# Attention over query tiles in an interleaved order, with two selection masks built inside it

## The chip, the cores and the metric

The kernel runs on one core of a Trainium2 chip. The metric is the device time in microseconds (us), the median of several runs. Before the change it is 3635.0 us (three runs, 3634.97 to 3648.03). The engines of the core are called PE (matrix products; its weight loads are listed apart as PEld), DVE (vector), ACT (activation functions), POOL and SP; DMA moves data.

## The reference

Two layers (DEPTH = 2) of a streaming encoder. 1024 new frames with 16 learned meta tokens in front, and 32 frames of a running stream with 128 cached keys, go through the same weights: 1072 tokens. What matters here is the attention of each layer: an indexer scores every admissible key, each query keeps its top k keys, and 8 query heads attend over them with 2 key heads.

```python
SEQ, DEC_SEQ, PAST_LEN, CHUNK, N_META, HEAD_DIM = 1024, 32, 128, 64, 16, 64
N_HEADS, N_KV_HEADS, IDX_HEADS, TOPK_MAX = 8, 2, 4, 256

def dsa_attend(q, qi, wi, q_chunk, k, v, ki, key_chunk, topk):
    s = jnp.einsum('bqhd,bld->bqhl', qi.astype(f32), ki.astype(f32)) * (IDX_DIM ** -0.5)
    score = jnp.einsum('bqh,bqhl->bql', wi.astype(f32), jax.nn.relu(s))
    adm = key_chunk[None, :] <= q_chunk[:, None]
    score = jnp.where(adm[None], score, -jnp.inf)
    _, idx = lax.top_k(score, topk)
    valid = key_chunk[idx] <= q_chunk[None, :, None]
    ...
    logits = jnp.einsum('bqhgd,bqkhd->bqhgk', q.astype(f32), kg.astype(f32)) * (HEAD_DIM ** -0.5)
    logits = jnp.where(valid[:, :, None, None, :], logits, -jnp.inf)
    p = jax.nn.softmax(logits, axis=-1)
    o = jnp.einsum('bqhgk,bqkhd->bqhgd', p, vg.astype(f32))
```

Around it stand a combined input projection, a gated convolution, gates, output projections and a squared-ReLU MLP, all in float32.

## The kernel before

Every engine has its own program, written out in order; semaphores tie them together. No scheduler decides anything. Each layer runs in stages: norm, input projection and indexer scores, convolution and gate products on PE while DVE searches the k-th largest score of every row bit by bit (L1510), masks (L1534), attention, merge, output projection, MLP.

The queries are in nine tiles. Tiles 0 to 7 have 128 rows each, and tile t sees its first 16 + 128 (t + 1) keys (EXT: 144, 272, 400, 528, 656, 784, 912, 1040). Tile 8, the special one, holds the 16 meta tokens and the 32 frames of the running stream: 48 rows, 176 keys. The list ORDER (L40) has the special tile first, then 0 to 7; before the change attention follows it. A tile has two key heads, so there are 18 pairs of a tile and a key head, counted i = 0 to 17; a pair has four query heads g.

A mask of a tile (L1534 to L1557, on DVE, for all tiles but 0) takes four steps: a count of the scores above the k-th and the places that equal it (L1538, L1540), a running rank of these (L1542, L1550), which of them are kept (L1552, L1554), and a factor (L1556). It reads the indexer scores SC and the row SB, and writes MB. PE starts attention only when all masks stand (the wait on topk_step, L644), and when ACT has loaded the keys KS and the first queries QS (L1028 to L1031).

Attention is a pipeline over the pairs. PE computes logits (L668) for pair i + 2, transposes the probabilities (L685) and multiplies them with V (L697) for pair i, key tile by key tile. DVE adds the mask and takes the row's least value (mask_row, L1585) for pair i + 2, copies the output of pair i - 1 from PSUM (outputs, L1606), takes the low part of that of pair i - 2 (L1613), and scales the probabilities (normalise, L1594 and L1596) for pair i + 1. ACT takes exponentials (L1043) for pair i + 1 and copies the transposed probabilities (L830). PE's transposition of a pair waits for the four scalings (p_ready, L684), and its logits wait for the mask two units back (masked, L660), since logits have two buffers in PSUM. The loops that set this order are:

```python
for i in range(NGRP + 1):                      # DVE, L1622
    for g in range(-1, GROUP):
        if (i + 2, g) in ROW_NO:
            mask_row(i + 2, g)
        if g == 0 and i:
            outputs(i - 1)
        if g == 2 and i > 1:
            o_lo_part(i - 2)
        if g >= 0 and i + 1 < NGRP:
            normalise(i + 1, g)
```

On PE (L706 to L713) each key tile of pair i brings first the logits of pair i + 2 that belong to it (query head g beside key tile g, the rest beside the last one), then the transposition of the next key tile, then the values. V (L192) holds, for each of ten key tiles and each key head, 64 columns of values and 64 columns of ones (L1353); the probabilities are in PA for two of three pairs and in PB, which lies over SC, for the third.

Of the kernel before, what the change touches and what calls it, by code (L numbers as in the profile page):

```python
# [102 lines left out]
ROW_UNITS = [(i, g) for i in range(NGRP) for g in range(0 if EXT[ORDER[i // NKV]] <= 1024 else -1, GROUP)]  # L103
# [17 lines left out]
def build(nc, d):  # L121
    ctx = ExitStack()
    with ctx:
# [90 lines left out]
        RANK = at("RANK", [P, EXT[7]], F32, r_q + 10 * 256 * 4)  # L214
# [74 lines left out]
        v_put, v_ones = sem("v_put"), sem("v_ones")  # L289
# [149 lines left out]
        def _(pe):  # L439
# [90 lines left out]
            for l in range(DEPTH):  # L530
# [297 lines left out]
        def _(act):  # L828
# [49 lines left out]
            for l in range(DEPTH):  # L878
# [48 lines left out]
                def put_v(n):  # L927
# [883 lines left out]
```

## Time and profile before

| what | value |
|---|---|
| median of the runs | 3635.0 us |
| profiled execution, whole | 3638.66 us |
| its span, first to last instruction | 3636.9 us |
| PE, PEld, DVE, ACT, POOL busy | 92%, 88%, 53%, 20%, 31% |
| mean granted TensorE clock | 0.954 of 2.4 GHz |
| chain that ended last, by engine | PE 68%, DVE 25%, issue 3%, ACT 3% |
| attention's logits to its last values, layer 0 | 609.7 to 811.0 us |
| the same, layer 1 | 2418.3 to 2623.1 us |

Times of instructions are in us from the start of the span, or in ns where a mean is given. A line number such as L668 is one of the kernel before. PE's products are pipelined, and their ends are modelled, so the distance between two starts says more than a duration. The granted clock is 1.00 at 2.4 GHz and 0.50 at 1.2 GHz; a value in between is a mean over a stretch that had both.

### The profile page before, as it was taken

Reading aid. Unit: us, or ns where it says so; the run is one execution under the profiler, and the core shown is the slowest. Engines: PE = TensorE matmul, PEld = TensorE weight load, DVE = VectorE, ACT = ScalarE, POOL = GpSimd, SP = SyncE. Lnnn points to the kernel's source line nnn. Section 1 sums busy time; section 2 is a strip of 40 time slices with the busy share of each in tenths; the row PEclk is TensorE's granted clock in tenths of the full one; section 3 lists DMA queues with packets and bytes.
Section 4 is the critical chain, followed back from the end, with each engine's and each line's share of the span. In section 5 each row is a group of like instructions: output and inputs, shape, how many; then the busy total and the mean of one; then the engine's idle time right before and its main releaser. Section 6 shows DMA issues by size and latency. Waiting matters only on the chain.

```text
span 3636.9 us, 49174 instructions
## 1 busy us (share of the span) xinstructions
PE 3357.8 (92%) x19604; PEld 3186.5 (88%) x19604; DVE 1926.7 (53%) x3186; ACT 740.8 (20%) x1255; POOL 1137.6 (31%) x483
## 2 busy tenths in 40 slices
PE   3989997999999999999749899969999999999996
PEld 2989996669989999999739899956699899999996
DVE  4239998645563332424472499976455623333244
ACT  2330112550330010101123301125513201001010
POOL 6013332004423443434350133310043243443341
PEclk8989997999999999999869899979999999999998
DMA  4111222003221111112121112220032211111121
GB/s 168 48 52 47 69 90 101 24 27 116 101 72 46 42 45 46 46 41 95 36 91 54 52 47 77 88 94 24 25 119 95 78 41 47 46 41 46 46 89 60
DMA packets 84981, 234.27 MB, mean 64 GB/s; under 512 B 12688, under 2 KB 37616, under 8 KB 83824
## 3 DMA queue, kind: packets, MB, share of 16 engines
q1 hardware_dynamic: 33552, 122.57, 10.1%
q10 hardware_dynamic: 51296, 109.88, 8.3%
q8 instruction: 90, 1.47, 0.2%
q14 instruction: 43, 0.35, 0.0%
HBM read 176.37 MB, written 56.05 MB: 64 GB/s over the span
## 4 chain that ended last, share of the span: by engine, by line
PE 68%; DVE 25%; issue 3%; ACT 3%; ACTq 1%; POOL 1%; DMA 0%; DVEq 0%; SPq 0%; POOLq 0%
PE PS L451 45%; DVE PASS L1496 12%; PE PS L550 5%; PE PS L697 4%; PE PS L460 4%; PE PS L668 3%; PE PS L685 2%; PE PS L580 2%; DVE TC L1516 1%; DVE HN L1250 1%; DVE TC L1511 1%; DVE H L1260 1%; PE PS L564 1%; DVE RANK L1550 1%; DVE X L1250 1%
## 5 line engine op out<-in xcount | busy, mean ns | idle before, releaser
L451 PE MATMUL PS<-H,W 128*128 128x358 f32 x8352 | 1380.9, 327 | 4.6 <-ACT SQ L1173 2.5
L451 PEld LDWEIGHTS PS<-H,W 128*128 128x128 f32 x8352 | 1376.8, 189 | 5.8 <-ACT SQ L1173 3.1
L373 POOL TENSOR_TENSOR W<-RAW,ones 128x1024 fp32r<-128x1024 f32 x202 | 389.7, 1929 | 2352.0 <-PE PS L451 1783.1
L451 PE MATMUL PS<-A,W 128*128 128x358 f32 x5760 | 950.0, 327 | 0.0
L451 PEld LDWEIGHTS PS<-A,W 128*128 128x128 f32 x5760 | 948.4, 189 | 1.5 <-issue 1.5
L375 POOL TENSOR_TENSOR W<-RAW,W 128x1024 fp32r<-128x1024 f32 x202 | 562.9, 2787 | 15.8
L1496 DVE TENSOR_SCALAR_CACHE_REDUCE PASS<-SC,TC,CST 48x176 bf16<-48x176 f32 x496 | 408.7, 882 | 2.2
L1697 DVE TENSOR_TENSOR X<-X,PS 128x1074 f32 (+1 forms) x48 | 61.1, 1274 | 440.6 <-PE PS L451 440.6
L550 PE MATMUL PS<-WQ,H 128*128 128x364 f32 (+1 forms) x1296 | 237.9, 339 | 49.7 <-DVE H L1260 19.4
L550 PEld LDWEIGHTS PS<-WQ,H 128*128 128x128 f32 (+1 forms) x1296 | 211.7, 184 | 65.1 <-issue 36.4
L1682 DVE TENSOR_TENSOR SQ<-SQ,RS 128x1074 f32<-128x1074 f32 x64 | 123.3, 1927 | 267.9 <-ACT SQ L1173 249.7
L1173 ACT ACTIVATE SQ<-PS 128x1074 f32<-128x1074 f32 x64 | 68.3, 1067 | 799.1 <-PE PS L451 795.8
L668 PEld LDWEIGHTS PS<-KS,QS 128*128 128x128 f32 (+1 forms) x704 | 116.7, 208 | 113.6 <-issue 100.1
L668 PE MATMUL PS<-KS,QS 128*128 128x16 f32 (+6 forms) x704 | 169.6, 372 | 44.7 <-DVE MB L1556 43.5
L1684 DVE TENSOR_TENSOR SQ<-SQ 128x1074 f32<-128x1074 f32 x64 | 198.3, 3099 | 2.2
L697 PE MATMUL PS<-PT,V 128*128 128x512 f32 (+3 forms) x368 | 196.6, 618 | 0.3
L460 PE MATMUL PS<-H,WR 128*128 128x358 f32 x1008 | 170.6, 330 | 0.0
L460 PEld LDWEIGHTS PS<-H,WR 128*128 128x128 f32 x1008 | 167.6, 191 | 0.0
L830 ACT ACTIVATE PT<-PS 128x512 f32<-128x512 f32 (+3 forms) x184 | 107.3, 583 | 180.4 <-PE PS L685 180.3
L830 ACT ACTIVATE A<-SQ 128x1074 f32 (+1 forms) x64 | 70.6, 1103 | 344.2 <-DVE SQ L1684 344.2
L1687 DVE TENSOR_TENSOR A<-SQ,A 128x1074 f32 x64 | 85.7, 1339 | 96.8 <-ACT A L830 96.8
L1695 DVE COPY X<-PS 128x1074 f32 x16 | 20.4, 1276 | 153.5 <-PE PS L451 153.5
(160 smaller groups left out, 2637.5 us busy)
## 6 DMA issues: line engine op xcount, KB each, us to landing
RAW<-in_w_slab SPq DMA_DIRECT2D x216, 512.0 KB, 3.4
gates<-GS ACTq DMA_DIRECT2D x32, 537.0 KB, 2.9
RAW<-in_w_qkv SPq DMA_DIRECT2D x16, 546.0 KB, 3.7
x_keep<-X ACTq DMA_DIRECT2D x16, 537.0 KB, 5.2
GA<-gates ACTq DMA_DIRECT2D x16, 537.0 KB, 3.7
GB<-gates ACTq DMA_DIRECT2D x16, 537.0 KB, 4.5
XT<-x_keep ACTq DMA_DIRECT2D x6, 1432.0 KB, 7.0
x_keep<-X ACTq DMA_DIRECT2D x6, 1432.0 KB, 5.9
```

What stands on the lines that cost most here:

```text
L373: g_.tensor_tensor(hi, raw, one, ALU.mult).then_inc(hi_split, 1)
L375: g_.tensor_tensor(lo, raw, hi.bitcast(F32), ALU.subtract).then_inc(raw_split, 1)
L451: mm = nc.tensor.matmul(PS[:, b0 + c, 0:CW], W[:, s, w, k, :], act[:, a, k, c * CW:(c + 1) * CW], start=(first and w == 0 and a == 0), sto ...
L460: mm = nc.tensor.matmul(PS[:, bank_, 0:CW], w[:, h, k, :], act[:, a, k, c * CW:(c + 1) * CW], start=(k == first and h == 0 and a == 0), st ...
L550: last = nc.tensor.matmul(PS[0:m, b, 0:QG], H[:, a, k, t * P:t * P + m], WQ[:, w, k, b * QG:(b + 1) * QG], start=(k == 0 and w == 0 and a ...
L668: last = nc.tensor.matmul(flat[0:m, c0 + dst:c0 + dst + w], QS[:, a % 3, GROUP * kv + q, 0:m], KS[:, 2 * kv + x, key:key + w], start=(x == ...
L697: nc.tensor.matmul(PS[:, 6 + kv, 0:GROUP * m], V[0:w, vt, kv, :], PT[0:w, u % 3, 0:GROUP * m], start=(kt == 0), stop=(kt == len(key_tiles( ...
L830: return nc.scalar.activation(out, in_, ACT.Copy)
L1496: did(V_.tensor_scalar(PASS[0:m, SC_OFF[t]:SC_OFF[t] + EXT[t]], row(t), at_least, cst["negk"][0:m, c:c + 1], op, ALU.add, accum_out=CNT[0: ...
L1682: V_.tensor_tensor(SQ[:, s, :], SQ[:, s, :], RS[:, :], ALU.mult).then_inc(up_scaled, 1)
L1684: V_.tensor_tensor(SQ[:, s, :], SQ[:, s, :], SQ[:, s, :], ALU.mult).then_inc(up_sq, 1)
L1687: V_.tensor_tensor(A[:, 1, jj, :].rearrange("p a n -> p (a n)"), SQ[:, s, :], A[:, 0, jj, :].bitcast(F32).rearrange("p a n -> p (a n)"), A ...
```

## The change

Attention's nine tiles follow a new list, TURN: 3, special, 4, 0, 5, 1, 6, 2, 7. ORDER still serves the projection and the indexer. The masks of the last two tiles (RANKED[-2] is tile 6, RANKED[-1] tile 7) are no longer built ahead of attention; their four steps, now functions of their own, stand at g == 1 of DVE's loop, at i = 2 to 5 for tile 6 and at i = 8 to 11 for tile 7. PE no longer waits for the masks; it waits for the keys in three parts instead of two. V of both key heads makes one stationary of 128 columns, without ones; the output of key head 1 then comes out in PSUM's rows 64 to 127. RANK moves to the room that V leaves, and PB is packed by the tile's own length, so that scores of tiles 6 and 7 outlive it.

```diff
+TURN = [3, SPECIAL, 4, 0, 5, 1, 6, 2, 7]
...
         def prob(i, g):
-            return PA[:, i % 3 * GROUP + g, :] if i % 3 < 2 else PB[:, g, :]
-        V = at("V", [P, 10, NKV, P], F32, r_q)
+            e = EXT[TURN[i // NKV]]
+            return PA[:, i % 3 * GROUP + g, :] if i % 3 < 2 else PB[:, g * e:(g + 1) * e]
+        V = at("V", [P, 10, NKV * HD], F32, r_q)
...
-                pe.wait_ge(v_ones, l + 1)
                 pe.wait_ge(past_in, (l + 1) * 32)
-                pe.wait_ge(mask0, (l + 1) * 2)
-                pe.wait_ge(topk_step, (l + 1) * N_TOPK)
...
-                        if a < 2:
-                            pe.wait_ge(ks_in[a], (l + 1) * 16)
+                        if a == 0:
+                            pe.wait_ge(ks_in[0], (l + 1) * 16)
+                            pe.wait_ge(ks_in[1], (l + 1) * 16)
+                        if a == 2:
+                            pe.wait_ge(ks_in[2], (l + 1) * 16)
...
-                    nc.tensor.matmul(PS[:, 6 + kv, 0:GROUP * m], V[0:w, vt, kv, :],
+                    nc.tensor.matmul(PS[:, 6 + kv, 0:GROUP * m], V[0:w, vt, :],
...
-                for i, cols in enumerate((slice(META0, NKEY), slice(0, META0))):
+                q_load(0)
+                for i, cols in enumerate((slice(META0, NKEY), slice(0, 4 * P), slice(4 * P, META0))):
                     act.dma_start(KS[:, :, cols].bitcast(F32), d["ks_keep"][:, :, cols]).then_inc(ks_in[i], 16)
-                    q_load(i)
-                q_load(2)
+                    if i:
+                        q_load(i)
...
-                V_.memset(V[:, :, :, HD:P], 1.0).then_inc(v_ones, 1)
...
+                def mask_count(t):
+
+                    m, e, c, mask, eq, _ = mask_views(t)
                     kth = TC[0:m, c:c + 1].bitcast(F32)
                     did(V_.tensor_scalar(mask, row(t), kth, cst["negk"][0:m, c:c + 1], ALU.is_gt, ALU.add,
                                          accum_out=CNT[0:m, c:c + 1]))
                     did(V_.tensor_scalar(eq, row(t), kth, None, ALU.is_equal))
                     settled()
...
+                for t in RANKED[:-2]:
+                    mask_count(t)
+                    mask_rank(t)
+                    mask_keep(t)
+                    mask_big(t)
...
-                        o = PS[0:HD, 6 + kv, 0:GROUP * m].rearrange("p (g o m) -> p g o m", o=2, m=m)
+                        o = PS[kv * HD:(kv + 1) * HD, 6 + kv, 0:GROUP * m].rearrange("p (g o m) -> p g o m", o=2, m=m)
...
                         if g == 0 and i:
                             outputs(i - 1)
+                        if g == 1 and 2 <= i < 6:
+                            (mask_count, mask_rank, mask_keep, mask_big)[i - 2](RANKED[-2])
+                        if g == 1 and 8 <= i < 12:
+                            (mask_count, mask_rank, mask_keep, mask_big)[i - 8](RANKED[-1])
```

Where the instructions stand. On DVE, at the end of the masks, before the change (ISA on L1585 is the mask added to logits with the row's least value; MB is a mask, A the later operand whose edge is cleared):

```order
L1554 SCALAR_TENSOR_TENSOR MB<-MB,SB 128x912
L1556 TENSOR_SCALAR MB<-MB 128x912
L1538 TENSOR_SCALAR MB,CNT<-SC,TC,CST 128x1040
L1540 TENSOR_SCALAR SB<-SC,TC 128x1040
L1542 TENSOR_SCALAR NEED<-CNT 128x1
L1550 SCALAR_TENSOR_TENSOR RANK<-SB 128x1040
L1552 SCALAR_TENSOR_TENSOR SB<-RANK,NEED,SB 128x1040
L1554 SCALAR_TENSOR_TENSOR MB<-MB,SB 128x1040
L1556 TENSOR_SCALAR MB<-MB 128x1040
L1563 MEMSET A 128x2x4x2
L1585 ISA PA,LEAST<-PS,MB 48x176
```

and in the change:

```order
L1575 TENSOR_SCALAR MB<-MB 128x656
L1545 TENSOR_SCALAR MB,CNT<-SC,TC,CST 128x784
L1547 TENSOR_SCALAR SB<-SC,TC 128x784
L1553 TENSOR_SCALAR NEED<-CNT 128x1
L1561 SCALAR_TENSOR_TENSOR RANK<-SB 128x784
L1567 SCALAR_TENSOR_TENSOR SB<-RANK,NEED,SB 128x784
L1569 SCALAR_TENSOR_TENSOR MB<-MB,SB 128x784
L1575 TENSOR_SCALAR MB<-MB 128x784
L1586 MEMSET A 128x2x4x2
L1608 ISA PA,LEAST<-PS,MB 128x528
```

The masks end with tile 5 (784 columns), and the first logits that DVE masks are those of tile 3 (528) and no longer of the special tile (48x176).

On DVE, the round i = 3 in the change, in which the special tile's key head 1 has its values, tile 4 (656 columns) is masked and scaled, and the rank of tile 6 (912 columns) is made (COPY takes the special tile's output out of PSUM):

```order
L1608 ISA PB,LEAST<-PS,MB 128x656
L1608 ISA LEAST 128x1
L1629 COPY O_71<-PS 64x2x48 x2
L1617 RECIPROCAL RDEN<-DEN 128x1
L1619 TENSOR_SCALAR PA<-PA,RDEN 128x656
L1608 ISA PB,LEAST<-PS,MB 128x656
L1608 ISA LEAST 128x1
L1553 TENSOR_SCALAR NEED<-CNT 128x1
L1561 SCALAR_TENSOR_TENSOR RANK<-SB 128x912
L1617 RECIPROCAL RDEN<-DEN 128x1
L1619 TENSOR_SCALAR PA<-PA,RDEN 128x656
L1608 ISA PB,LEAST<-PS,MB 128x656
```

The two rows of the rank stand between a mask and the scaling that PE's transposition waits for.

On ACT, the loads ahead of attention before (ks_keep and qs_keep are in DRAM):

```order
L1014 DMA gates<-GS 128x1074
...
L1029 DMA KS<-ks_keep 128x4x176
L1025 DMA QS<-qs_keep 128x8x48
L1029 DMA KS<-ks_keep 128x4x1024
L1025 DMA QS<-qs_keep 128x1024 x2
```

and in the change:

```order
L1017 DMA gates<-GS 128x1074
...
L1028 DMA QS<-qs_keep 128x1024
L1033 DMA KS<-ks_keep 128x4x176
L1033 DMA KS<-ks_keep 128x4x512
L1028 DMA QS<-qs_keep 128x8x48
L1033 DMA KS<-ks_keep 128x4x512
L1028 DMA QS<-qs_keep 128x1024
```

The first logits now need the first three of these loads; the keys of 2 MB come in two halves.

## Rows read from the trace of the kernel before

**Rows 1.** The line of the logits, L668: what ended PE's idle time (us, times)

```profile
  DVE MB L1556: 43.5, 2
```

**Rows 2.** Stretches: us, busy time (instructions) of PE, PEld, DVE, ACT, POOL, clock, DMA share, GB/s

```profile
589.70:609.70 20.00, 0.01 (x1) 0.00 (x1) 19.32 (x20) 2.35 (x2) 4.84 (x2) 0.60 0.69 239
592.00:600.00 8.00, 0.00 (x0) 0.00 (x0) 7.86 (x8) 1.28 (x1) 2.77 (x1) 0.61 1.01 311
614.30:640.30 26.00, 23.98 (x111) 18.47 (x112) 13.52 (x69) 10.90 (x42) 0.00 (x0) 0.67 0.11 33
640.30:681.00 40.70, 35.95 (x167) 24.06 (x165) 23.12 (x81) 19.28 (x50) 0.00 (x0) 0.92 0.07 20
703.00:785.00 82.00, 82.00 (x398) 54.23 (x397) 52.33 (x131) 50.39 (x96) 0.00 (x0) 1.00 0.04 14
2394.80:2418.30 23.50, 0.04 (x2) 0.03 (x1) 22.73 (x25) 2.35 (x2) 4.44 (x2) 0.60 0.58 203
```

**Rows 3.** Instructions in time, DVE, 595 to 609.6 us: start, us, engine, line, operation

```profile
595.03 1.22 DVE L1538 TENSOR_SCALAR_CACHE_REDUCE MB<-SC,TC,CST 128x912 bf16<-128x912 f32 x1
...
596.90 0.15 DVE L1542 TENSOR_SCALAR NEED<-CNT 128x1 f32<-128x1 f32 x1
...
599.05 1.17 DVE L1552 SCALAR_TENSOR_TENSOR SB<-RANK,NEED,SB 128x912 f32<-128x912 f32 x1
...
601.83 1.36 DVE L1538 TENSOR_SCALAR_CACHE_REDUCE MB<-SC,TC,CST 128x1040 bf16<-128x1040 f32 x1
...
609.44 0.07 DVE L1563 MEMSET A<- 128x16 f32 x1
```

**Rows 4.** Instructions in time, ACT's queue, 590 to 600 us

```profile
592.91 0.76 ACTq L1029 DMA_DIRECT2D KS<-ks_keep  x1
```

**Rows 5.** DMA issues, 591 to 594.6 us: size, us to landing

```profile
KS<-ks_keep ACTq DMA_DIRECT2D x1, 2048.0 KB, 11.1
```

**Rows 6.** Instructions in time, the joint of two pairs at 682 us

```profile
681.97 0.49 DVE L1596 TENSOR_SCALAR PB<-PB,RDEN 128x528 f32<-128x528 f32 x1
...
682.78 1.12 PE L697 MATMUL PS<-PT,V 16*128 16x512 f32 x2
...
683.83 1.11 PE L668 MATMUL PS<-KS,QS 128*128 128x16 f32 x6
...
684.78 0.62 PE L685 MATMUL PS<-CST,PB 128*128 128x128 f32 x4
684.98 0.84 DVE L1585 CUSTOM_DVE_ANT_0 PA<-PS,MB 128x656 f32<-128x656 f32 x1 [2.52 <-PE PS L668]
```

**Rows 7.** Groups by form, DVE, 609 to 812 us: count, busy us, mean ns, idle before

```profile
L1606 DVE COPY O<-PS 64x256 f32<-64x256 f32 x32 | 13.3, 415 | 20.0 <-PE PS L697 19.5
...
L1585 DVE CUSTOM_DVE_ANT_0 PB<-PS,MB,TAIL 128x1024 f32<-128x1024 f32 x4 | 5.1, 1279 | 0.6 <-PE PS L668 0.6
...
L1585 DVE CUSTOM_DVE_ANT_0 PB<-PS,MB 128x656 f32<-128x656 f32 x4 | 3.4, 839 | 3.3 <-PE PS L668 3.3
...
L1596 DVE TENSOR_SCALAR PA<-PA,RDEN 128x1040 f32<-128x1040 f32 x4 | 3.0, 761 | 0.1
...
L1596 DVE TENSOR_SCALAR PA<-PA,RDEN 128x656 f32<-128x656 f32 x4 | 2.2, 562 | 0.1
```

**Rows 8.** Instructions in time, PE, 750 to 790 us: tile 6

```profile
754.16 0.60 PE L685 MATMUL PS<-CST,PB 128*128 128x128 f32 x4
...
765.63 0.60 PE L685 MATMUL PS<-CST,PB 128*128 128x128 f32 x4
...
766.93 0.60 PE L685 MATMUL PS<-CST,PB 128*128 128x128 f32 x4
...
769.53 0.60 PE L685 MATMUL PS<-CST,PA 128*128 128x128 f32 x4
```

**Rows 9.** Instructions in time, 51 to 53 us: before the first norm is applied

```profile
51.69 1.12 DVE L1353 MEMSET V<- 128x1280 f32 x1 [3.07 <-PE PS L520]
52.31 0.21 ACT L830 ACTIVATE RS<-PS 128x50 f32<-128x50 f32 x1
```

More of the change, by code:

```diff
@@ L102 @@
 NGRP = 9 * NKV
-ROW_UNITS = [(i, g) for i in range(NGRP) for g in range(0 if EXT[ORDER[i // NKV]] <= 1024 else -1, GROUP)]
+ROW_UNITS = [(i, g) for i in range(NGRP) for g in range(0 if EXT[TURN[i // NKV]] <= 1024 else -1, GROUP)]
 ROW_NO = {u: k for k, u in enumerate(ROW_UNITS)}
@@ L213, in build @@
         assert SC_COLS * 2 <= 2 * NKEY * 4
-        RANK = at("RANK", [P, EXT[7]], F32, r_q + 10 * 256 * 4)
+        RANK = at("RANK", [P, EXT[7]], F32, r_q + 10 * NKV * HD * 4)
+        assert 10 * NKV * HD + EXT[7] <= 10 * 256
         PT = at("PT", [P, 3, 512], F32, r_q + 10 * 256 * 4)
@@ L288, in build @@
         cache_out = sem("cache_out")
-        v_put, v_ones = sem("v_put"), sem("v_ones")
+        v_put = sem("v_put")
         turned, turned_out = sem("turned"), sem("turned_out")
@@ L324, in build @@
         N_TOPK = 8 + 11 + 11 * BITS + 1 + 8 * 7 + 1
-        STEPS = [(a, kv, kt) for a in range(9) for kv in range(NKV) for kt in range(len(key_tiles(ORDER[a])))]
+        STEPS = [(a, kv, kt) for a in range(9) for kv in range(NKV) for kt in range(len(key_tiles(TURN[a])))]
         NU = len(STEPS)
@@ L676, in turn_p @@
                     a, kv, kt = STEPS[u]
-                    t, i = ORDER[a], NKV * a + kv
+                    t, i = TURN[a], NKV * a + kv
                     m = ROWS[t]
@@ L690, in values @@
                     a, kv, kt = STEPS[u]
-                    t = ORDER[a]
+                    t = TURN[a]
                     m = ROWS[t]
@@ L931, in put_v @@
                     act.wait_ge(sb_copied, nn + 1)
-                    copy(V[0:m, t, :, 0:HD], SB[0:m, C_V:C_IW].rearrange("p (v c) -> p v c", v=NKV))\
+                    copy(V[0:m, t, :], SB[0:m, C_V:C_IW])\
                         .then_inc(v_put, 1)
@@ L1049, in _ @@
                 for u, (a, kv, kt) in enumerate(STEPS):
-                    t, now = ORDER[a], NKV * a + kv
+                    t, now = TURN[a], NKV * a + kv
                     m, w, n = ROWS[t], key_tiles(t)[kt][2], len(key_tiles(t))
@@ L1533, in _, with mask_views @@
                 V_.memset(MB[0:CHUNK, MB_OFF[0] + N_META + CHUNK:MB_OFF[0] + EXT[0]], -BIG).then_inc(mask0, 1)
-                for c, t in enumerate(RANKED):
-                    m, e = ROWS[t], EXT[t]
-                    mask, eq, rank = MB[0:m, MB_OFF[t]:MB_OFF[t] + e], SB[0:m, 0:e], RANK[0:m, 0:e]
+                def mask_views(t):
+                    m, e, c = ROWS[t], EXT[t], RANKED.index(t)
+                    return m, e, c, MB[0:m, MB_OFF[t]:MB_OFF[t] + e], SB[0:m, 0:e], RANK[0:m, 0:e]
+                def mask_count(t):
+                    m, e, c, mask, eq, _ = mask_views(t)
                     kth = TC[0:m, c:c + 1].bitcast(F32)
@@ L1541, in _, with mask_rank @@
                     settled()
+                def mask_rank(t):
+                    m, e, c, _, eq, rank = mask_views(t)
                     did(V_.tensor_scalar(NEED[0:m, c:c + 1], CNT[0:m, c:c + 1], -1.0, None, ALU.mult))
@@ L1551, in _, with mask_keep @@
                     settled()
+                def mask_keep(t):
+                    m, e, c, mask, eq, rank = mask_views(t)
                     did(V_.scalar_tensor_tensor(eq, rank, NEED[0:m, c:c + 1], eq, ALU.is_le, ALU.mult))
@@ L1555, in _, with mask_big @@
                     settled()
+                def mask_big(t):
+                    mask = mask_views(t)[3]
                     did(V_.tensor_scalar(mask, mask, BIG, None, ALU.mult))
                     settled()
-                assert k_[0] == N_TOPK, (k_[0], N_TOPK)
+                for t in RANKED[:-2]:
[3 more added lines that the diff above has]
+                    mask_big(t)
                 dve.wait_ge(gates_stored[0], (l + 1) * 8 * 16 + 16)
@@ L1599, in outputs @@
                     a, kv = divmod(i, NKV)
-                    m = ROWS[ORDER[a]]
+                    m = ROWS[TURN[a]]
                     dve.wait_ge(pv_done, l * NU + ENDS[i])
@@ L1632, in _ @@
                 o_lo_part(9 * NKV - 1)
+                assert k_[0] == N_TOPK, (k_[0], N_TOPK)
                 with dve.Fori(0, NMERGE // 2) as g:
```

24 lines of the change are left out of this document (12 added, 12 removed).

## The prediction

> **What bounds the kernel now.** I read the page first, then the waits of PE, the stretches of one layer, and last single instructions at the joints. PE is busy 92% of the span, so only time in which PE stands idle or runs slowly can be won. The layer has two such places that the change touches. The first is the gap between the last gate product and the first attention score (logit): PE waits for DVE's last mask, 43.5 us in both layers [rows 1], and the stretch shows it as 20.0 us and 23.5 us with DVE busy throughout [rows 2]. The second is attention itself. Its end is all PE: from 703 to 785 us PE is busy 82.0 of 82.0 us at clock 1.00, with DVE at 64% [rows 2]. Its start is not: in the stretch of the special tile and tile 0 the mean clock is 0.67, that is some 17 us of 26 at 1.2 GHz, and in that of tiles 1 and 2 PE is idle for 4.7 of 40.7 us and the clock is 0.92 [rows 2]. The reader is to see that the small tiles are slow and the large ones are not.
>
> Why small tiles are slow shows at a joint between two pairs (a pair is one tile and one key head; 18 per layer, numbered i from 0). DVE's fourth scaling for the next pair starts at 681.97 and ends at 682.46; only then can PE do the last transposition, the values of the old pair (682.78) and the first logits of the pair two ahead (683.83), and only then DVE's next round starts with a mask at 684.98 [rows 6]. So one round of DVE and this handoff of 2.5 us follow each other, whatever the other engines do. A pair takes the longer of PE's work in it and 2.5 us plus DVE's round. For large tiles PE's work is longer; for small ones DVE's round is.
>
> **The change part by part.** The sums are made against the profiled execution: span 3636.9 us, 3638.66 us with what lies around it, 3.66 us above the median of 3635.0. The difference is applied to the median.
>
> Start. Two masks leave the path before attention: tile 6 from 595.03 and tile 7 up to 609.44, 14.4 us [rows 3]. What is late next is the keys. PE now needs the first half of them (1 MB), the short piece and tile 3's queries. The old whole load of 2 MB was issued at 592.91 and landed after 11.1 us, at 604.0 [rows 4, 5]. Until 600.0 the queues moved 8 us x 311 GB/s = 2.5 MB [rows 2]; now the gate store (0.54 MB), the queries (0.5), the short keys (0.35), the half (1.0) and some of a weight slab stand ahead of the first logit, about 2.5 MB too: 600.4. Bounds: 597.5 if the weight slab stays out of the way, 604 if the half lands no sooner than the whole. Layer 0 starts 609.7 - 600.4 = 9.3 us earlier; in layer 1 the gap was 3.5 us longer [rows 2], so 12.8 us.
>
> Prologue. Before, the first transpositions came 4.6 us after the first logit (609.7 to 614.3), because the first tile had 48 rows and 176 columns. Now eight rows of tile 3 come first, each with two 496-column and four 16-column products. A comparable row of six products took 0.95 us at 2.4 GHz (683.83 to 684.78, four products of its own tile being shorter [rows 6]). PE has been idle by then and the clock is at 0.60 in the mean over the gap, thus at 1.2 GHz at its end [rows 2]. I take 1.65 us a row, between 0.95 and twice that and nearer to the double. 8 x 1.65 + 0.8 for the last mask + 0.6 for one scaling = 14.6, so +10.0 us. If the clock returned with the first dense logits it would be 5 us less; at 1.9 us a row 2 us more.
>
> Pairs. Large tiles at 2.4 GHz: a key tile costs 1.30 us (765.63 to 766.93), and tile 6 with tile 7's logits took 15.37 us a pair (754.16 to 769.53), of which 8 x 1.30 are its own [rows 8]. With the small tile's cheap logits beside them (0.2 to 0.5 us a row, estimated from the 0.95) the pairs of tiles 3, 4, 5, 6 come to 7.5, 8.9, 10.8 and 12.5 us, and tile 7 at the end stays as it was, 26.2 us for two. With 1.8 us of wait at the first one: 2 x 39.7 + 26.2 + 1.8 = 107.4 us.
>
> Small tiles: DVE's round is four masks of the tile after, four scalings (0.11 us above the mean of the row, for the reciprocal), two copies out of 0.42 us and a low part, taken as a copy less its overlap, 0.34. A mask takes 0.84 us for tile 4 and 1.28 for tile 7, a scaling 0.56 and 0.76 [rows 7], the others in proportion to their columns; each mask gives back some 0.07 us of overlap. Into rounds 2 to 5 and 8 to 11 go pieces of the masks: for tile 6 the count 1.87 us, the rank 2.15, the keep and the last step together 2.78 (2.35 and 0.43) [rows 3], for tile 7 by its columns 2.1, 2.4, 2.6 and 0.5. Example, pair 3 (special tile, head 1): masks of tile 4 3.1 + copies 0.6 + low part 0.3 + scalings of tile 4 2.7 + rank 2.15 = 8.8, and the handoff 1.95 (shorter after the special tile): 10.8 us, where PE's own work is 5.1. Likewise pair 2 10.3, tile 0 9.0 and 10.3, tile 1 12.5 (with tile 7's keep) and 11.7, tile 2 11.8 and 13.0: 89.4 us. Of the pieces, those in pairs 2, 3, 10 and 11 are on the path (7.1 us); those beside tiles 4 and 5 (2.35 + 0.43 + 2.1 + 2.4) lie beside PE.
>
> The sum of the pairs at 2.4 GHz is 196.8 us; before it was 196.8 (614.3 to 811.0) in layer 0 and 200.2 in layer 1, slow clock included. So the new order moves the waits and does not remove them: the cheap tiles are now each beside a large one whose masks and scalings stretch DVE's round.
>
> Clock. In the stretch of tiles 1 and 2 it was at 1.2 GHz for 16% of the time, with PE busy 88% [rows 2]. PE's share in the new small pairs is lower, 50 to 82%. 16% of 89 us, half of it lost, is 7; with the slow start of the large tile behind, 8 us a layer. Pair 0 runs its first 5 us slowly (2.3 us lost), if the clock returns about 22 us after PE's restart as in this layer (17 us of the stretch from 614.3 at half). For a quicker return, which dense logits may bring, I take off 3 in all. Bounds of the clock together: +2 and +16 us.
>
> Rest. The ones in V are no longer written: the memset took 1.12 us, but ACT's copy that DVE needs next ends at 52.52, 0.3 us before the memset [rows 9]; I take 0.2 us a layer, bounds 0 and 1.1. V's stationary keeps 128 columns, 64 useless ones replaced by the other head, so the products are as long as before: 0; bounds -0.05 and +0.05 us for each of 184 steps, 9 us in all either way. The copies read another half of PSUM's rows: 0, with 0.42 us as now.
>
> Sum. Layer 0: -9.3 + 10.0 + (196.8 + 2.3 + 8 - 3 - 196.8 = 7.3) - 0.2 = +7.8. Layer 1: -12.8 + 10.0 + 3.9 - 0.2 = +0.9. Together +8.7: 3647.4 for the profiled execution, **3644 us** on the median.
>
> **The rivals.**
>
> Full interleave, faster. If DVE's rounds did overlap with PE's work across pairs, the small pairs would cost PE's work alone, 2 x (5.1 + 6.5 + 8.4 + 10.2) = 60.4 instead of 89.4 us, and the clock's 8 would go too: 37 us a layer, 3644 - 74 = 3570; half of it 3607. For it: DVE is at 64% and has room [rows 2]. Against it: the joint of rows 6, which the code keeps for every pair. The Trainium skill ("Perfetto Trace Analysis", Optimization Strategy) says that kernels with several regimes may gain when these are interleaved; by that rule this case is the outcome. The trace here agrees only as far as engine sums go, since the 2.5 us of handoff stay in each pair [rows 6].
>
> Clock falls in every small block, slower. PE idles half of the special pairs and a third of tiles 0 and 1, and the engine may stay at 1.2 GHz through each of the four blocks. Then each handoff grows by 2.0 us (values and first logits doubled), 16 us for eight, and the large tile behind each block loses 3.4: 30 us instead of 8, so 3644 + 2 x 22 = 3688. It decides as soon as more than about a third of the small pairs' time is slow. For it: 17 slow us of 26 when PE was 92% busy with 48-row products [rows 2]. Against it: tiles 1 and 2, at 0.92. [...]
>
> Keys late. If the half lands with the old whole at 604, both layers lose 3.6 us and the prologue's slow part moves with it: 3644 + 7 to 9 = 3652. For it: one queue serves all these loads. Against: half the bytes.
>
> **How the numbers follow.** A difference below 0.5% (18 us) is about what a measurement of this kernel can't tell from none: 3617 to 3653. My forecast has 0.55, 3624 to 3664 by its own bounds (start 3.5, prologue 5, pairs 4 and clock 7 us a layer, most of them independent): 0.47 within, 0.08 slower. Full or half interleave 0.12, faster. The clock 0.18, slower. Late keys 0.15, half of it on either side of 3653. Together 0.12 faster, 0.55 same, 0.33 slower. The range takes a part of both outer cases: 3615 to 3672.
>
> **What would show it.** In the profile after: the first logits at about 600 and 2405 us; the wait of PE for a mask gone from the gap; the first transpositions not before 612; DVE's rounds in pairs 2, 3, 10 and 11 without idle time, PE waiting there for scalings; tile 4 to 6 pairs at 8.9 to 12.5 us; a clock below 1.00 in the middle of attention, not only at its start. I am wrong if the small pairs take PE's work alone (interleave), or if the attention's end moves by more than 15 us in either layer.

## The result, and the profile after

The change takes 3675.1 us (median of four runs, 3674.6 to 3675.7), where the kernel before takes 3635.4 in the same comparison: a ratio of 1.010, 95% interval 1.0086 to 1.0114 (it goes by the means; one of the four runs before took 3648.0, and by the medians it would be 1.011). That is slower by about 1%. The forecast was 3644, with 3615 to 3672 around it. The result lies 3 us above its upper end, and by the ratio (3635.0 x 1.010 = 3671) just inside; the forecast leaned to this side.

The profiled execution has a span of 3672.8 us, 35.9 more than before. The loss is in both attentions. From the first logits to the last values they take 230.3 and 230.9 us instead of 201.4 and 204.8. Layer 0's first logits come 8.7 us earlier: PE's wait ahead of them is 12.3 us instead of 20.0, and the gate products ended 1.0 earlier. In layer 1 the wait is 12.2 us instead of 23.5, and the stages between the two attentions took 0.7 less. So layer 0's attention ends 20.2 us later than before, and layer 1 adds 14.1.

What ended PE's idle time in the whole profile after (engine, line, what it waited for: us in total, times, longest). The wait for the mask of [rows 1] is gone, and two shorter waits for the keys stand in its place:

```profile
PE PS L688 <- DVE PA L1619: 29.1, 28, 1.7
PE PS L671 <- DMA KS<-ks_keep: 24.5, 2, 12.3
...
PE PS L688 <- DVE PB L1619: 12.9, 10, 1.5
```

PE's transpositions (L688) wait 42.0 us for DVE's scalings (L1619), where the same two lines were 16.1 before:

```profile
PE PS L685 <- DVE PA L1596: 11.1, 18, 0.9
...
PE PS L685 <- DVE PB L1596: 5.0, 8, 1.0
```

The stretches of layer 0 in the profile after (us; busy time with instructions of PE, PEld, DVE, ACT, POOL; clock, DMA share, GB/s), to be read beside [rows 2]:

```profile
592.00:600.98 8.98, 0.00 (x0) 0.03 (x1) 2.05 (x2) 1.28 (x1) 1.76 (x1) 0.55 1.04 320
600.98:615.98 15.00, 13.58 (x48) 12.16 (x49) 6.35 (x19) 3.31 (x8) 0.00 (x0) 0.50 0.26 96
615.98:636.40 20.42, 20.04 (x96) 12.03 (x97) 10.46 (x44) 12.13 (x34) 0.00 (x0) 0.90 0.08 26
636.40:661.20 24.80, 18.62 (x72) 14.57 (x71) 16.77 (x46) 8.15 (x23) 0.00 (x0) 0.59 0.07 22
661.20:683.00 21.80, 21.77 (x115) 14.21 (x115) 12.22 (x42) 12.41 (x34) 0.00 (x0) 1.00 0.08 24
683.00:711.00 28.00, 23.27 (x93) 15.25 (x94) 18.83 (x54) 12.40 (x26) 0.00 (x0) 0.82 0.06 20
```

The reader is to see three things. Until 601 PE waits while the queues are full. The eight rows of the prologue run at 1.2 GHz throughout. And after a stretch at full clock the special block (636 to 661) and the block of tile 0 (683 to 711) bring the clock down again; before, the stretch from 703 to 785 was at 1.00 throughout [rows 2].

PE at the start and at the special tile's key head 1 (pair 3), in order of time (start, us, engine, line, operation; in brackets the idle time before it and what ended it):

```profile
600.98 13.58 PE L671 MATMUL PS<-KS,QS 128*128 128x16 f32 x48 [12.30 <-DMA KS<-ks_keep]
615.98 2.28 PE L688 MATMUL PS<-CST,PA 128*128 128x128 f32 x4 [1.41 <-DVE PA L1619]
...
640.52 0.22 PE L688 MATMUL PS<-CST,PA 48*48 48x48 f32 x1 [1.01 <-DVE PA L1619]
642.02 0.27 PE L688 MATMUL PS<-CST,PA 48*48 48x48 f32 x1 [1.29 <-DVE PA L1619]
643.19 0.27 PE L688 MATMUL PS<-CST,PA 48*48 48x48 f32 x1 [0.90 <-DVE PA L1619]
...
643.95 2.04 PE L671 MATMUL PS<-KS,QS 128*128 128x16 f32 x6
...
647.28 5.31 PE L671 MATMUL PS<-KS,QS 128*128 128x16 f32 x18
```

And DVE in the same pair:

```profile
642.83 0.30 DVE L1619 TENSOR_SCALAR PA<-PA,RDEN 48x176 f32<-48x176 f32 x1
646.03 0.84 DVE L1608 CUSTOM_DVE_ANT_0 PB<-PS,MB 128x656 f32<-128x656 f32 x1 [2.89 <-PE PS L671]
...
649.28 0.84 DVE L1608 CUSTOM_DVE_ANT_0 PB<-PS,MB 128x656 f32<-128x656 f32 x1 [1.16 <-PE PS L671]
```

This is the joint of [rows 6] at the low clock. PE has waited for three scalings, the clock has fallen at 640.7, and now each engine waits for the other: DVE 2.89 us for the first logits, which take 2.04 us for six products, and again 1.16 us for the second. The same row of logits stands with 1.11 us in [rows 6], at 2.4 GHz.

The pairs, measured from the fourth transposition of a pair's first key tile to that of the next pair (layer 0; the clock is the mean over the pair; the last column is the same pair where a run had it at or near 1.00, from e3_beside, e4_fill and g1_turn_warm below, in either layer, with its clock in brackets where it was lower):

| pair, tile | forecast | change | clock | at 2.4 GHz |
|---|---|---|---|---|
| 0, 1: tile 3 | 7.5, 7.5 | 7.51, 7.38 | 0.84, 1.00 | 7.51 (0.84), 7.38 |
| 2, 3: special | 10.3, 10.8 | 10.52, 13.00 | 0.88, 0.50 | 10.52, 10.67 (0.86) |
| 4, 5: tile 4 | 8.9, 8.9 | 11.37, 9.85 | 0.78, 1.00 | 8.99, 9.85 |
| 6, 7: tile 0 | 9.0, 10.3 | 9.30, 11.77 | 1.00, 0.86 | 9.30, 10.43 |
| 8, 9: tile 5 | 10.8, 10.8 | 14.62, 11.31 | 0.77, 1.00 | 11.36, 11.31 |
| 10, 11: tile 1 | 12.5, 11.7 | 12.83, 14.17 | 0.96, 0.79 | 12.84, 11.82 |
| 12, 13: tile 6 | 12.5, 12.5 | 14.78, 13.06 | 0.88, 1.00 | 13.12, 13.06 |
| 14, 15: tile 2 | 11.8, 13.0 | 11.98, 14.17 | 1.00, 0.88 | 11.98, 13.11 |
| 16, 17: tile 7 | 13.1, 13.1 | 13.02, 12.90 | 1.00, 1.00 | 13.02, 12.90 |
| sum | 195.0 | 213.5 | 0.89 | 199.2 |

The forecast's 196.8 is the 195.0 of the table with the 1.8 us up to the first fourth transposition. The pairs at full clock came out 4.2 us above it; the clock took 14.4 us (14.9 in layer 1), and all of it lies in pairs 3, 4, 7, 8, 11, 12 and 15, the second of a small tile and the first of the large one behind it.

What PE did before the clock fell, and while it stayed up (stretches, columns as above):

```profile
636.40:640.70 4.30, 2.74 (x17) 2.12 (x16) 4.13 (x11) 0.89 (x5) 0.00 (x0) 1.00 0.00 0
640.70:661.20 20.50, 15.88 (x56) 12.45 (x55) 12.64 (x36) 7.26 (x18) 0.00 (x0) 0.50 0.08 26
683.80:688.50 4.70, 3.11 (x13) 1.73 (x13) 2.78 (x9) 1.42 (x3) 0.00 (x0) 1.00 0.01 3
731.60:736.30 4.70, 1.80 (x10) 1.04 (x8) 4.56 (x10) 0.00 (x0) 0.00 (x0) 1.00 0.00 0
...
668.00:683.00 15.00, 14.97 (x78) 9.70 (x77) 7.10 (x27) 8.27 (x26) 0.00 (x0) 1.00 0.11 36
```

Each of the three falls shown follows some 4.5 us in which PE was busy for 38 to 66%, with no single wait of PE above 1.5 us. The first low stretch lasted 20.5 us, well into tile 4.

### The profile page after: what moved, and what is told of

The parts are those of the page before. It is cut to its first block, busy times and chain, and to the rows that moved or that the text cites. A ratio compares the mean times of both kernels' runs of the same rounds, so it can differ in the third digit from the quotient of the medians.

```text
span 3672.8 us, 49190 instructions
## 1 busy us (share of the span) xinstructions
PE 3380.9 (92%) x19604; PEld 3199.0 (87%) x19604; DVE 1929.0 (53%) x3184; ACT 741.1 (20%) x1255; POOL 1137.8 (31%) x483
## 4 chain that ended last, share of the span: by engine, by line
PE 84%; DVE 7%; issue 3%; ACT 3%; POOL 1%; ACTq 1%; DMA 1%; DVEq 0%; SPq 0%; POOLq 0%
PE PS L454 62%; PE PS L553 5%; PE PS L700 4%; PE PS L463 4%; PE PS L671 3%; PE PS L688 2%; PE PS L583 2%; DVE HN L1254 1%; DVE PA L1608 1%; DVE H L1264 1%; PE PS L567 1%; DVE X L1254 1%; DVE X L1339 1%; ACT SB L833 1%; ACT H L1139 1%
## 5 line engine op out<-in xcount | busy, mean ns | idle before, releaser
L671 PEld LDWEIGHTS PS<-KS,QS 128*128 128x128 f32 (+1 forms) x704 | 129.3, 229 | 103.0 <-issue 84.4
L671 PE MATMUL PS<-KS,QS 128*128 128x16 f32 (+5 forms) x704 | 187.3, 400 | 26.7 <-DMA KS<-ks_keep 24.5
L700 PE MATMUL PS<-PT,V 128*128 128x512 f32 (+3 forms) x368 | 204.9, 641 | 0.3
L688 PEld LDWEIGHTS PS<-CST,PA 128*128 128x128 f32 (+3 forms) x488 | 60.1, 139 | 66.3 <-DVE PA L1619 38.4
```

The lines of the kernel that those rows point to most:

```text
L671: last = nc.tensor.matmul(flat[0:m, c0 + dst:c0 + dst + w], QS[:, a % 3, GROUP * kv + q, 0:m], KS[:, 2 * kv + x, key:key + w], start=(x == ...
L688: last = nc.tensor.transpose(PS[0:w, 4 + u % 2, g * m:(g + 1) * m], prob(i, g)[0:m, dst:dst + w], cst["ident"][0:m, 0:m])
L700: nc.tensor.matmul(PS[:, 6 + kv, 0:GROUP * m], V[0:w, vt, :], PT[0:w, u % 3, 0:GROUP * m], start=(kt == 0), stop=(kt == len(key_tiles(t)) ...
```

## The experiments

Two questions were open: whether the excess belongs to the new order, to the mask pieces, or to the clock; and whether another arrangement is faster than both kernels. Ratios are to the kernel before, measured on the same chip beside each group of runs; its median there was 3639 to 3643 us, single runs from 3634.5 to 3650, so a difference is read from the ratio.

**Sorted order, the rest of the change kept (e1_sorted).**

```diff
-TURN = [3, SPECIAL, 4, 0, 5, 1, 6, 2, 7]
+TURN = [SPECIAL] + list(range(SPECIAL))
```

> The change with the list TURN set back to the sorted order (special, 0 to 7); masks of tiles 6 and 7 inside attention in the same rounds, keys in three loads and V without ones stay. Theory A (the new order is what costs: its waits and the clock falls they cause, some 18 us a layer): attention is that of before plus the mask pieces that find no cover in the sorted order (rounds 2 to 5 and 8 to 9 wholly, 11.3 us, and 1.5 of round 10, in all 12.8 a layer), the start 8.7 and 12 us earlier: 3635 - 20.7 + 25.6 = 3640 us. Theory B (the pieces of the masks, the loads or V cost it, whatever the order): as slow as the change, 3665 to 3675 us.

Measured 3663.2 us, 1.0062 (1.0045 to 1.0079). Neither theory holds: without the new order most of the loss is still there. The pieces in rounds 2 to 5 and 8 to 11 add 25.1 us to layer 0's pairs (220.7 against 195.6 before), not 12.8. A wait of that run and two stretches show why. First DVE, the count of tile 6 ahead of a scaling:

```profile
624.22 1.22 DVE L1545 TENSOR_SCALAR_CACHE_REDUCE MB<-SC,TC,CST 128x912 bf16<-128x912 f32 x1
```

Then PE, whose transposition waits 1.44 us for that scaling:

```profile
626.64 0.47 PE L688 MATMUL PS<-CST,PA 128*128 128x128 f32 x1 [1.44 <-DVE PA L1619]
```

Then the stretches from the end of that wait on:

```profile
626.70:647.20 20.50, 17.69 (x46) 10.24 (x47) 9.95 (x36) 5.87 (x18) 0.00 (x0) 0.50 0.08 26
647.20:699.00 51.80, 45.83 (x177) 30.50 (x176) 27.30 (x82) 20.10 (x51) 0.00 (x0) 0.77 0.07 21
```

A piece that DVE does on the path leaves PE waiting, and the clock falls behind that wait as it does with the new order. In the kernel before, PE's longest wait for a scaling in pairs 2 and 3 was 0.5 us, and the clock that had risen at 631.3 stayed up until 651.8. So order and pieces are not two costs that add up: this run has the pieces without the order (1.0062), e3_beside has the order without pieces on the path (1.0066), and both together make 1.0100. They are two ways to the same cost.

**Masks of tiles 6 and 7 ahead again (e2_ahead).**

```diff
-for t in RANKED[:-2]:
+for t in RANKED:
...
-                        if g == 1 and 2 <= i < 6:
...
```

> The change with the masks of tiles 6 and 7 built ahead of attention again (all 8 before the first logits); order, loads and V stay. The start comes 8.7 and about 11.5 us later than in the change. Theory A (the pieces cost only the 7.1 us a layer of pairs 2, 3, 10 and 11): 3675 + 20 - 14 to 16 = 3679 to 3681 us, the rounds 2, 3 and 10 shorter by 1.9, 2.2 and 2.6 us. Theory B (the pieces are most of the excess of 18 us a layer): 3675 + 20 - 30 or more, below 3665 us.

Measured 3677.5 us, 1.0104 (1.0088 to 1.0121), 1.5 us below theory A's lower end, though by other terms. Pairs 2, 3, 10 and 11 became 1.9, 1.9, 2.1 and 1.1 us shorter, together 6.9 where the forecast had 7.1. But pairs 0, 4, 12 and 16 gave back 3.7 of it, since the clock's falls now lay there, so layer 0's pairs lost only 3.2 us. The first transpositions came 5.8 us later and not 8.7, since PE's first two rows of logits need no mask and ran beside the last one.

**Mask pieces beside the large tiles (e3_beside).**

```diff
-                        if g == 1 and 2 <= i < 6:
-                            (mask_count, mask_rank, mask_keep, mask_big)[i - 2](RANKED[-2])
...
+BESIDE = [(0, RANKED[-2], (4, 1)), (1, RANKED[-2], (5, 1)), (2, RANKED[-2], (8, 1)), (3, RANKED[-2], (9, 1)),
+          (0, RANKED[-1], (12, 1)), (1, RANKED[-1], (12, 3)), (2, RANKED[-1], (13, 1)), (3, RANKED[-1], (13, 3))]
+                        for step, t, at_ in BESIDE:
+                            if (i, g) == at_:
+                                (mask_count, mask_rank, mask_keep, mask_big)[step](t)
```

> The change with the mask pieces moved to rounds beside large tiles: tile 6's at i = 4, 5, 8, 9, tile 7's all four at i = 12 and 13. In the change PE came 0.9, 2.0, 1.9, 2.2, 3.9 and 4.2 us later than DVE there, so DVE has that much room. Theory A: 7.1 us a layer leave the path, 0.6 come back in round 12, the clock falls a little less: 3675 - 13 to 20 = 3655 to 3662 us; still slower than before, since order and clock stay. Theory B (the pieces are most of the excess): 3645 us or less.

Measured 3663.2 us, 1.0066 (1.0049 to 1.0083), 1 us above theory A's upper end. The pieces cost next to nothing in their new rounds: tile 6's second pair stays at 13.06 us, and its first takes 13.51 us at full clock (g1_turn_warm) where it takes 13.12 without them (e4_fill).

**Needless transpositions ahead of PE's waits (e4_fill).**

```diff
+FILL = {3: (1, 2, 3), 4: (2, 3), 7: (2, 3), 8: (2, 3), 11: (1, 2, 3), 12: (2, 3), 15: (3,), 16: (3,)}
...
+                        if kt == 0 and i in FILL and g in FILL[i]:
+                            f0 = g * m if m == P else GROUP * m
+                            for _f in range(6):
+                                nc.tensor.transpose(PS[0:P, 4 + u % 2, f0:f0 + P], cst["ident"], cst["ident"])
                         if kt == 0:
                             pe.wait_ge(p_ready, (l * NGRP + i) * GROUP + g + 1)
```

> The change with six needless transpositions of the identity put on PE ahead of 18 of its waits for a scaling in each layer (pairs 3, 4, 7, 8, 11, 12, 15, 16), into PSUM columns that the next transposition overwrites or that lie beside it; 0.7 us each time at 2.4 GHz, about what PE waits there. Theory A (the clock falls because PE waits there, and the slow stretches cost some 10 us a layer): with the clock at 2.4 GHz in the special block alone pairs 3 and 4 lose 3.7 us a layer, 3668; in all blocks some 10 us a layer, 3655 us. Rival (the waits are DVE's alone, the slow clock hides in them or does not answer to such work): 3675, up to 3685 where the added work stands in the way.

Measured 3658.6 us, 1.0051 (1.0034 to 1.0068). With more work on PE the kernel is about 0.5% (some 18 us) faster than the change. The special block of that run as a stretch:

```profile
636.40:661.20 24.80, 21.29 (x128) 16.87 (x127) 20.86 (x58) 11.34 (x30) 0.00 (x0) 0.93 0.07 22
```

The logits that stand beside pair 3 on PE:

```profile
643.81 1.15 PE L671 MATMUL PS<-KS,QS 128*128 128x16 f32 x6
...
645.66 2.02 PE L671 MATMUL PS<-KS,QS 128*128 128x16 f32 x12
```

And the masks on DVE that follow them:

```profile
645.00 0.84 DVE L1614 CUSTOM_DVE_ANT_0 PB<-PS,MB 128x656 f32<-128x656 f32 x1 [1.69 <-PE PS L671]
...
647.00 0.83 DVE L1614 CUSTOM_DVE_ANT_0 PB<-PS,MB 128x656 f32<-128x656 f32 x1
```

The clock is 0.93 instead of 0.59, six logits take 1.15 us instead of 2.04, DVE's wait is 1.69 instead of 2.89, and the second wait is gone. Pair 3 took 10.67 us (forecast 10.8), pair 7 10.43 (10.3), pair 11 11.82 (11.7). That shows the clock as the cause in these pairs: DVE's work is unchanged, and PE's has grown.

**The kernel before with PE busy in the gap (f1_warm).**

```diff
+                for _f in range((42, 50)[l]):
+                    nc.tensor.matmul(PS[:, 7, 0:512], cst["ident"], CST[:, 0:512], start=True, stop=True)
                 pe.wait_ge(mask0, (l + 1) * 2)
```

> The kernel before with 42 (layer 0) and 50 (layer 1) needless 512-column products on PE, into a PSUM bank that nothing holds then, between the last gate product and the wait for the masks; at 0.43 us each 18 and 21.5 us of a gap of 20.0 and 23.5 us. Theory (the low clock at attention's start is what PE's idle gap leaves behind, and costs time): pairs 0 to 2 run at 2.4 GHz, 4.7, 5.3 and 6.2 us instead of 6.2, 6.9 and 6.8, the prologue 1.2 us shorter: -5 us a layer, in layer 1 up to -8 since pair 4 there was slow too: 3621 to 3625 us. Rival (the clock falls anyway in the small tiles' pairs, where PE waits for DVE): the gain is under 2 us a layer, 3632 to 3635 us.

Measured 3679.0 us, 1.0103 (1.0086 to 1.0120). The size was misjudged: one product took 0.87 us at 2.4 GHz, so 42 of them stood 17 us past the masks. The clock can be read all the same. The row of the products on PE:

```profile
590.98 36.32 PE L644 MATMUL PS<-CST 128*128 128x512 f32 x84 [1.16 <-ACT GS L1013]
```

And three stretches, the products, the first logits and the special tile's pairs:

```profile
590.98:627.40 36.42, 36.42 (x88) 16.26 (x88) 18.21 (x19) 1.28 (x1) 3.84 (x2) 1.00 0.37 131
627.40:632.70 5.30, 3.27 (x22) 1.76 (x21) 3.91 (x24) 2.06 (x10) 0.00 (x0) 1.00 0.02 5
632.70:649.70 17.00, 16.39 (x68) 13.15 (x67) 7.31 (x40) 7.17 (x31) 0.00 (x0) 0.50 0.10 31
```

It was up through the whole gap, and fell 6 us after the first logits, when PE had been busy for 3.27 of 5.30 us. So a gap filled alone is not enough; the rival holds that the small tiles bring the clock down themselves.

**Order of the change, pieces beside large tiles, gap and waits filled (f2_turn_warm, g1_turn_warm).**

```diff
+                for _f in range((22, 22)[l]):
+                    nc.tensor.matmul(PS[:, 7, 0:512], cst["ident"], CST[:, 0:512], start=True, stop=True)
...
+                            for _f in range(FILL.get((i, g), 0)):
+                                nc.tensor.transpose(PS[0:P, 4 + u % 2, f0:f0 + P], cst["ident"], cst["ident"])
```

> The change with the mask pieces beside large tiles, 22 needless products in the gap before the first logits, and needless transpositions ahead of the waits in pairs 3, 4, 7, 8, 11, 12, 15, 16. Theory (order and waits cost little at 2.4 GHz; the clock is the cost): pair lengths measured at clock 1.00 so far add up to 199 us with the pieces on the path, 193 without; prologue 10 instead of 15 us: against 3663 with the pieces beside large tiles alone, -5 and -15 a layer: 3623 us, below before. Rival (the added work stands in the way as much as it helps): 3645 to 3655 us.

Measured 3654.5 us, 1.0038 (1.0024 to 1.0052): the rival's time, because 22 products kept the first logits some 8 us behind the keys' landing in each layer (602.0 and 2418.4 against 609.7 and 2426.5). With 11 instead:

> As f2_turn_warm (order of the change, pieces beside large tiles, needless work), with 11 products in the gap instead of 22, since one took 0.87 us at 2.4 GHz and not the 0.43 counted, so that 22 stood 8.6 us in front of the first logits; more needless transpositions in pairs 15 and 16. Theory (pairs at 2.4 GHz cost what was forecast for them, the clock is the rest): 3654.5 - 17.2 - 1 = 3636 us, level with before. Rival (with a shorter warm stretch the clock falls again in the prologue): 3645 us.

Measured 3640.8 us, 1.0002 (0.9990 to 1.0014): level with before. The prologue of that run, its first logits and its first transposition on PE:

```profile
601.14 7.56 PE L673 MATMUL PS<-KS,QS 128*128 128x16 f32 x48 [1.30 <-issue]
610.11 0.33 PE L695 MATMUL PS<-CST,PA 128*128 128x128 f32 x1 [1.42 <-DVE PA L1626]
```

And layer 1's attention as a stretch, with its prologue from 2420 on:

```profile
2420.00:2617.40 197.40, 188.37 (x971) 124.49 (x971) 122.65 (x359) 107.52 (x245) 0.00 (x0) 0.99 0.05 17
```

At full clock the prologue takes 9.0 us instead of 15.0, and layer 1's pairs 193.3 us instead of 214.1, of which the moved pieces are some 7. In layer 0 the clock still fell at the special block (631.3 to 651.7).

**Sorted order, tile 7's mask alone inside, gap and waits filled (f3_sorted_warm, g2_sorted_warm, g3_sorted_plain, h1_sorted_warm).**

```diff
-TURN = [3, SPECIAL, 4, 0, 5, 1, 6, 2, 7]
+TURN = [SPECIAL] + list(range(SPECIAL))
...
-for t in RANKED[:-2]:
+for t in RANKED[:-1]:
...
+                        if g == 1 and 10 <= i < 14:
+                            (mask_count, mask_rank, mask_keep, mask_big)[i - 10](RANKED[-1])
```

> The change with the sorted order; only tile 7's mask inside attention, in rounds 10 to 13, where PE came 1.1, 1.0, 2.2 and 2.1 us later than DVE before; 25 and 33 needless products in the shorter gap, two or three needless transpositions ahead of the waits at g = 2 and 3 of pairs 4 to 13. Theory (with the clock up the mask pieces cost what they exceed DVE's room by, 2.9 us): start 7.6 earlier, clock 5 to 7 better: -10 to -12 a layer against before, 3612 to 3616 us. Rival (pieces in the sorted order bring more, as with both masks there: 12 us a layer more than counted): 3635 to 3640 us.

(PE's waits for the three loads of the keys are moved to the tiles that need them in this order.) Measured 3649.4 us, 1.0034 (1.0021 to 1.0047), again with too many products in the gap: the first logits stood 10 us behind the last mask in layer 0, 14 in layer 1. Pairs 4 to 17 ran at 1.00, and the four pieces cost what they exceeded DVE's room by: pairs 10 to 12 became 0.5, 1.0 and 0.7 us longer. With 12 and 16 products, and needless transpositions in pairs 0 to 3 too:

> As f3_sorted_warm (sorted order, tile 7's mask alone inside), with 12 and 16 products in the gap instead of 25 and 33, which stood 10.3 and 14 us in front of the first logits, and needless transpositions in pairs 0 to 3 too. Theory: 3649.4 - 24.5 = 3625, with pairs 0 to 3 at 2.4 GHz another 3 to 4 us a layer: 3617 to 3625 us. Rival (the clock falls in pairs 0 to 3 whatever stands there, since the 48-row products leave PE waiting): 3625 us and those pairs still at 5.9 to 9.7 us.

Measured 3620.9 us, 0.9953 (0.9940 to 0.9965). The same arrangement without any needless work:

> Sorted order, tile 7's mask alone inside attention (rounds 10 to 13), keys in three loads, V without ones; no needless work. Theory (a piece costs what it exceeds DVE's room beside a large tile by): start 7.6 us earlier, pieces 3.0 us a layer as measured with the clock up: 4.6 a layer faster than before, 3626 to 3631 us. Rival (the pieces bring the clock down in the large tiles, as both masks did in rounds 2 to 11): no gain, 3636 to 3642 us.

Measured 3636.6 us, 0.9992 (0.9984 to 1.0001): the rival's outcome, no gain that can be told. In its profile pairs 3, 4 and 6 are at 0.54, 0.66 and 0.75, and layer 0's pairs sum to 207.2 us where g2_sorted_warm has 198.0. Last, more needless work in pairs 4 to 7, none in pairs 8 to 13:

```diff
-FILL = {..., (4, 2): 2, (4, 3): 2, (5, 2): 3, (5, 3): 3, (6, 2): 3, (6, 3): 3, (7, 2): 3, (7, 3): 3, (8, 2): 3, ...}
+FILL = {..., (4, 2): 4, (4, 3): 4, (5, 2): 6, (5, 3): 6, (6, 2): 6, (6, 3): 6, (7, 2): 5, (7, 3): 6}
```

> As g2_sorted_warm, with needless transpositions only where the clock fell without them: twice as many in pairs 4 to 7, none in pairs 8 to 13, which ran at 2.4 GHz without any. Theory (the clock is up as long as PE's waits in these pairs are filled): pairs 5 and 6 at 8.5 and 10.2 us instead of 10.1 and 11.8, pairs 8, 9 and 12 together 1.1 us shorter, -4.4 us a layer: 3612 us. Rival (where the clock falls in a layer is moved by the work, not prevented): 3618 to 3623 us, with other pairs slow.

Measured 3612.7 us, 0.9919 (0.9905 to 0.9933), faster than both kernels, and pairs 5 and 6 at 8.48 and 10.25 us as expected. Its stretches of layer 0, from 602 to 703, against 0.67 and 0.92 in [rows 2]:

```profile
602.00:623.00 21.00, 20.07 (x101) 15.91 (x100) 11.43 (x66) 8.52 (x35) 0.00 (x0) 0.67 0.26 92
623.00:703.00 80.00, 78.31 (x423) 54.20 (x423) 52.91 (x168) 43.34 (x109) 0.00 (x0) 1.00 0.09 27
```

**V alone, in the kernel before (f4_vonly).**

```diff
-V = at("V", [P, 10, NKV, P], F32, r_q)
+V = at("V", [P, 10, NKV * HD], F32, r_q)
...
-V_.memset(V[:, :, :, HD:P], 1.0).then_inc(v_ones, 1)
```

> The kernel before with V of both key heads as one 128-column stationary and no ones, nothing else. Forecast: the products are as long as before, the memset was hidden but for 0.2 us a layer: 3635, within 2 us. Rival (a product costs another 0.05 us, or a copy out of the upper rows costs more): up to 9 us either way, 3626 or 3644 us.

Measured 3642.0 us against 3640.3, 1.0003 (0.9994 to 1.0013): no change, as forecast.

## Why the prediction came out too low

The sign of the forecast was right, and the form of its argument; one term of the sum was half of what it should have been, and one was small by 2%. By its own sign of being wrong it failed: attention's end moved by 20.2 us in layer 0, where 15 was its limit. The profiled executions differ by 35.9 us where the forecast had 8.7. Of these 27 us some 15 are the clock's (7.1 and 7.6 a layer), 8 the pairs' work (4.2 a layer), and 4 the start, the prologue and the rest.

- **Start.** The first logits stood at 600.98 (forecast 600.4). The keys were what came late, as said: PE waited 12.3 and 12.2 us for them, where the forecast leaves 10.7 in both layers. In layer 0 the gate products ended 1.0 us earlier and hid most of that; layer 1's wait shrank by 11.3 us (forecast 12.8). Its first logits stood at 2426.6; the prediction's "about 2405" leaves out that layer 0 ends later. The rival of late keys did not occur: the first half landed at 600.7.
- **Prologue.** 15.0 us (forecast 14.6), a row 1.68 us (1.65).
- **Pairs, their form.** The longer of PE's work and of handoff plus DVE's round: at or near full clock the small pairs came within 0.4 us of that forecast, as the last column of the table shows. Full interleave did not come. Of the pieces those in pairs 2, 3, 10 and 11 were on the path, 6.9 us against 7.1 (e2_ahead), and the others were hidden.
- **Pairs, their size.** 199.2 us at 2.4 GHz against 195.0. Pairs 5, 8, 9, 12 and 13, of large tiles, were taken 0.5 to 1.0 us too short: "0.2 to 0.5 us" for a row of a small tile's logits. Tile 6's second pair took 13.06 us, 8 x 1.30 of it its own, which leaves 0.67 for each of four rows of tile 2's logits.
- **Clock.** This is the step that failed: "16% of 89 us, half of it lost, is 7; with the slow start of the large tile behind, 8 us a layer", 7.3 with pair 0 and the quick return. It cost 14.4 us, near the upper bound of 16. The error was to carry over a share of time from the sorted order's tiles 1 and 2. In the new order PE waits longer at a time, up to 1.7 us for a scaling where it had waited 1.0 at most. In each of the four blocks the clock fell, each time with a wait of 1.0 to 1.5 us in the 4.5 us ahead; before, it fell at 651.8 and 662.0 with waits of 0.8 us at most, so a fall does not need waits as long as these. That PE's waits bring the falls is shown by e4_fill, which filled them; that their length decides is not shown. And the fall reaches into the large tile behind, where PE's work is the path: pairs 4, 8 and 12 alone lost 7.3 us.
- **The rival on the clock.** Its mechanism is what happened; its price was twice too high (30 us a layer; measured 14.4). The loss of a slow handoff was about right: in pair 3 DVE's first wait grew by 1.2 us (2.89 against 1.69 in e4_fill) and a second one of 1.16 came, 2.3 in all where the rival had 2.0. But only the second pair of a block was slow, four handoffs and not eight (7.1 us against 16), and the large tiles behind lost 7.3 us and not 13.6, the last of them nothing. The Trainium skill ("TensorE: Matmul & The Clock Gate", HAM oscillation — how this bites in real kernels) has each burst of products start at the low clock, in a kernel where a burst is shorter than the wait for a load behind it. That is another case than this one, where no wait ahead of a fall in attention was above 1.5 us; the trace has the low clock in the second pair of a block (0.50 to 0.88) and hardly in the first (0.88 to 1.00).
- **Rest.** V and its memset: nothing (f4_vonly).

The sum again with what was measured: layer 0, -8.8 + 10.5 + 18.5 = 20.2, of the 18.5 some 4 from the pairs' work and 14.4 from the clock. The prologue holds another 6 us of low clock (15.0 against 9.0 in g1_turn_warm), which the forecast had in its 1.65 us a row. Together that is some 20 us of clock in each layer, and without most of it the order of the change, with its pieces beside large tiles, is level with a kernel before that has slow stretches of its own (g1_turn_warm). What the order alone is worth with the clock up was not measured apart from the pieces and the earlier start.

What the runs do not settle is when the clock falls. In g1_turn_warm it fell at 631.3 in layer 0 and not at the same place in layer 1, with the same instructions. Where a fall lies differs between layers and between kernels whose attention is the same, and with it a layer's pairs differ by up to 14 us: 195.6 and 199.0 in the kernel before, 209.2 and 195.7 with V changed alone.

## What to carry to other kernels

Where waits bring an engine's clock down, as PE's here, a wait is priced twice: once as itself, and once in the slower work behind it, which may lie in a stage that had no wait. So count the places where a change makes PE wait, and charge each with the pair behind it, not with a mean clock. And where such waits cannot be removed, work that nobody needs, put in front of them and no longer than they are, can give time back: here 0.5% in the change (e4_fill), and 0.7% between g3_sorted_plain and h1_sorted_warm, with 12 and 16 products in the gap ahead.

## What was not expected of the hardware

- PE's clock came back late, and not as soon as PE was busy: in the change it worked from 600.98 and the clock rose at 620.2; in g1_turn_warm it stayed at 0.50 from 631.30 to 651.70 while PE counted as busy for all of it:

```profile
627.00:631.30 4.30, 4.30 (x25) 2.39 (x22) 1.29 (x5) 1.57 (x6) 0.00 (x0) 1.00 0.40 122
631.30:651.70 20.40, 20.40 (x78) 17.02 (x77) 12.27 (x38) 5.97 (x19) 0.00 (x0) 0.50 0.09 27
```

  Here the 4.3 us before the fall count as busy too, so busy time alone, whose ends are modelled, does not tell a fall in advance.
- A float32 product of 512 columns leaves two records in the trace, 0.43 us apart at 2.4 GHz: 84 records and 36.3 us for the 42 products of f1_warm, two for each product with V (782.78 in [rows 6]). The count of products for the gap took one record for a product and so was wrong by two.
- ACT's issue of the second half of the keys held its queue for 3.71 us, where that of the whole load took 0.76 before [rows 4]:

```profile
593.21 3.71 ACTq L1033 DMA_DIRECT2D KS<-ks_keep  x1
```

  It came behind the first logits' loads and cost nothing here: ACT's first exponential, at 603.59, waited 4.69 us for DVE.
